# Input projection of a hybrid layer: three eighths of the row modulation and of the row split move to GpSimd

### What does this kernel compute?

```python
def modulate(h, shift, scale):
    return h * (1.0 + scale) + shift
...
    h = modulate(rms_norm(x, norm1_w), sh1, sc1)          # 2048 latent tokens x 1024
    hc = modulate(rms_norm(xc, norm1_w), csh1, csc1)      # 256 context tokens x 1024
    proj = h @ w_in
    ...
        kv_c = hc @ w_in[:, K_OFF:HY_OFF]
```

### Which lines change?

Blocks 0 to 4 of every part are modulated by VectorE and blocks 5 to 7 by GpSimd; ScalarE no longer modulates. ScalarE casts a part in two pieces, each after the engine that modulated it; VectorE subtracts blocks 0 to 4, GpSimd blocks 5 to 7, and a k job waits for both. The cast of the first weights comes ahead of the cast of part 0. The places of the later parts in the programs of the three engines are also changed, as the last hunks show.

```diff
--- before.py
+++ after.py
@@ -713,9 +713,10 @@
         w_hi = e.sem("s3_weights_high")
         w_lo = e.sem("s3_weights_low")
         mod_v = e.sem("s3_modulated_v")
-        mod_a = e.sem("s3_modulated_a")
+        mod_p = e.sem("s3_modulated_p")
         h_hi = e.sem("s3_rows_high")
-        lo = e.sem("s3_rows_low")
+        lo_v = e.sem("s3_rows_low_v")
+        lo_p = e.sem("s3_rows_low_p")
         mm = e.sem("s3_product")
         rd = e.sem("s3_product_read")
         aux = e.sem("s3_norm_and_swap_product")
@@ -737,8 +738,6 @@
                 return g.hcT[:, :, :], hch[:, :, :], hcl[:, :, :], 1
             cs = slice((n - 1) * 512, n * 512)
             return g.hT[:, :, cs], hh[:, :, cs], hl[:, :, cs], 0
-
-        by_vector = [5, 5, 4, 2, 2]
 
         def width(kind):
             return C if kind == "kc" else 512
@@ -792,7 +791,8 @@
                 if r == first_job[pc]:
                     pe.wait_ge(w_lo, pc + 1)
                 if kind in ("kc", "k"):
-                    pe.wait_ge(lo, part + 1)
+                    pe.wait_ge(lo_v, part + 1)
+                    pe.wait_ge(lo_p, part + 1)
                 bank(r)
                 if kind in ("kc", "vc"):
                     high, low, N = hch, hcl, C
@@ -859,18 +859,12 @@
                 act.wait_ge(ldw[n % 2], 16 * (n // 2 + 1))
                 act.copy(wh[:, n % 2, :, :], w[:, n % 2, :, :]).then_inc(w_hi, 1)
 
-            def modulate(n):
-                x, _, _, a = rows(n)
-                for k in range(by_vector[n], KT):
-                    ins = act.activation(x[:, k, :], x[:, k, :], ACT.Identity, bias=g.mods[:, a, k:k + 1],
-                                         scale=g.scale1[:, a, k:k + 1])
-                ins.then_inc(mod_a, 1)
-
             def rows_high(n):
                 x, high, _, _ = rows(n)
                 act.wait_ge(mod_v, n + 1)
-                act.wait_ge(mod_a, n + 1)
-                act.copy(high, x).then_inc(h_hi, 1)
+                act.copy(high[:, 0:5, :], x[:, 0:5, :]).then_inc(h_hi, 1)
+                act.wait_ge(mod_p, n + 1)
+                act.copy(high[:, 5:KT, :], x[:, 5:KT, :]).then_inc(h_hi, 1)
 
             def weigh(n):
                 kind, _, _ = qk[n]
@@ -897,12 +891,11 @@
                 dst = g.hy_dram[ct // 4].rearrange("(p q) c -> p q c", q=Q)[:, :, (ct % 4) * P:(ct % 4 + 1) * P]
                 act.dma_start(dst, z).then_inc(st_z, 16)
 
-            modulate(0)
+            weights_high(0)
             rows_high(0)
-            weights_high(0)
-            modulate(1)
             rows_high(1)
             act.wait_ge(zeroed, 1)
+            split = 2
             for job in jobs:
                 kind, ct, n = job
                 r = at[job]
@@ -929,10 +922,9 @@
                     if ct >= 7 and n == 0:
                         act.wait_ge(conv, ct - 6)
                     act.copy(u[:, 1 + n * 512:1 + (n + 1) * 512], mp[:, r % 4, :]).then_inc(rd, 1)
-                if kind == "vc" or (kind == "k" and n + 3 <= CH):
-                    part = 2 if kind == "vc" else n + 3
-                    modulate(part)
-                    rows_high(part)
+                if kind in ("vc", "v") and split <= CH:
+                    rows_high(split)
+                    split += 1
                 if r in split_at:
                     weights_high(split_at.index(r))
                 if kind == "h" and ct >= 7 and n == 2:
@@ -947,15 +939,15 @@
 
             def modulate(n):
                 x, _, _, a = rows(n)
-                for k in range(by_vector[n]):
+                for k in range(5):
                     ins = ve.tensor_scalar(x[:, k, :], x[:, k, :], g.scale1[:, a, k:k + 1], g.mods[:, a, k:k + 1],
                                            ALU.mult, ALU.add)
                 ins.then_inc(mod_v, 1)
 
             def rows_low(n):
                 x, high, low, _ = rows(n)
-                ve.wait_ge(h_hi, n + 1)
-                ve.tensor_tensor(low, x, high.bitcast(F32), ALU.subtract).then_inc(lo, 1)
+                ve.wait_ge(h_hi, 2 * n + 1)
+                ve.tensor_tensor(low[:, 0:5, :], x[:, 0:5, :], high[:, 0:5, :].bitcast(F32), ALU.subtract).then_inc(lo_v, 1)
 
             def weights_low(n):
                 ve.wait_ge(w_hi, n + 1)
@@ -993,14 +985,12 @@
             weights_low(0)
             modulate(2)
             rows_low(1)
-            rotate(0)
-            rows_low(2)
-            modulate(3)
-            modulate(4)
-            for n in range(1, NQ):
+            for n in range(NQ):
+                rotate(n)
+                if n + 3 <= CH:
+                    modulate(n + 3)
                 if n + 2 <= CH:
                     rows_low(n + 2)
-                rotate(n)
                 for m in range(1, 4):
                     if (n + 1 < NQ and at[qk[n]] <= split_at[m] < at[qk[n + 1]]) or (n == NQ - 1 and split_at[m] >= at[qk[n]]):
                         if split_at[m] < at[hy[0]]:
@@ -1025,6 +1015,23 @@
 
         @block.gpsimd
         def _(pool):
+            def modulate(n):
+                x, _, _, a = rows(n)
+                for k in range(5, KT):
+                    ins = pool.tensor_scalar(x[:, k, :], x[:, k, :], g.scale1[:, a, k:k + 1], g.mods[:, a, k:k + 1],
+                                             ALU.mult, ALU.add)
+                ins.then_inc(mod_p, 1)
+
+            def rows_low(n):
+                x, high, low, _ = rows(n)
+                pool.wait_ge(h_hi, 2 * n + 2)
+                pool.tensor_tensor(low[:, 5:KT, :], x[:, 5:KT, :], high[:, 5:KT, :].bitcast(F32), ALU.subtract).then_inc(lo_p, 1)
+
+            modulate(0)
+            modulate(1)
+            rows_low(0)
+            modulate(2)
+            rows_low(1)
             for n, (kind, ct, c) in enumerate(qk):
                 N = width(kind)
                 pool.wait_ge(rotd, n + 1)
@@ -1038,6 +1045,10 @@
                     else:
                         dst = g.kc_dram[:, h, :]
                     pool.dma_start(dst, src).then_inc(st_q[n % 2], 16)
+                if n + 3 <= CH:
+                    modulate(n + 3)
+                if n + 2 <= CH:
+                    rows_low(n + 2)
             for b in range(2):
                 pool.wait_ge(st_q[b], 32 * ((NQ - b + 1) // 2))
 
```

### What does the profiler show before the change?

One profiled execution on the slowest core, in us unless ns is written; L12 is line 12 of the kernel. 1 busy time (PEld: TensorE's weight loads), 2 busy tenths in 40 slices (PEclk: granted clock), 3 DMA queues, 4 the chain that ended last, 5 costly groups with the idle time before them and its releaser, 6 DMA issues. The chain is left out here.

```text
span 2589.1 us, 42851 instructions
## 1 busy us (share of the span) xinstructions
PE 2258.3 (87%) x15061; PEld 1537.9 (59%) x15062; DVE 1354.9 (52%) x2313; ACT 1138.5 (44%) x2057; POOL 504.5 (19%) x844
## 2 busy tenths in 40 slices
PE   4896999999869998579999999829899999888997
PEld 1434777888646665346666666626565666555664
DVE  4644786323225554345555555336556766555773
ACT  2645422222134443245554545225455655455662
POOL 1652011000010110001222222232222122222211
PEclk8998999999979998689999999859999999999999
DMA  4994122221293442502222112349886998787993
GB/s 155 337 299 131 56 53 73 82 65 49 59 227 90 112 108 61 158 25 70 74 74 74 57 54 66 114 156 321 267 291 229 359 307 266 252 254 239 309 307 111
DMA packets 241121, 413.61 MB, mean 160 GB/s; under 512 B 25364, under 2 KB 128668, under 8 KB 235924
## 3 DMA queue, kind: packets, MB, share of 16 engines
q1 hardware_dynamic: 162757, 337.65, 39.1%
q0 software_dynamic: 18608, 44.71, 7.4%
q10 hardware_dynamic: 59616, 29.38, 4.2%
HBM read 344.44 MB, written 76.85 MB: 163 GB/s over the span
## 5 line engine op out<-in xcount | busy, mean ns | idle before, releaser
L804 PE MATMUL ps_proj<-sb_hTh,sb_winh 128*128 128x512 f32 x576 | 233.9, 406 | 5.4 <-DVE sb_hTl L958 2.7
L2486 PE MATMUL ps_byp<-sb_w,sb_gT 128*128 128x512 f32 x512 | 232.8, 597 | 2.3 <-ACT sb_gT L2295 2.3
L806 PE MATMUL ps_proj<-sb_hTh,sb_winl 128*128 128x512 f32 x576 | 225.3, 391 | 0.0
L805 PE MATMUL ps_proj<-sb_hTl,sb_winh 128*128 128x512 f32 x576 | 224.9, 391 | 0.0
L1936 DVE CUSTOM_DVE_ANT_0 sb_lead<-ps_S,sb_mask 128x640 f32<-128x640 f32 x128 | 105.1, 821 | 125.8 <-PE ps_S L1760 125.8
L1855 ACT ACTIVATE sb_lead<-sb_lead,sb_nm 128x640 f32<-128x640 f32 x128 | 106.2, 830 | 116.6 <-DVE sb_nm L1940 116.6
L1758 PE MATMUL ps_S<-sb_kT,sb_qb 64*128 64x256 f32 x256 | 95.8, 457 | 69.8 <-DVE sb_mx L1936 51.9
L2486 PEld LDWEIGHTS ps_byp<-sb_w,sb_gT 128*128 128x128 f32 x512 | 92.1, 190 | 95.9 <-issue 91.8
L804 PEld LDWEIGHTS ps_proj<-sb_hTh,sb_winh 128*128 128x128 f32 x576 | 108.7, 189 | 33.4 <-issue 4.1
L1849 ACT COPY sb_lead<-ps_PT 128x512 f32<-128x512 f32 x160 | 89.3, 580 | 85.1 <-PE ps_PT L1749 85.1
L1760 PE MATMUL ps_S<-sb_kT,sb_qb 64*128 64x384 f32 x256 | 125.9, 574 | 0.0
(11 more groups left out here) (312 smaller groups left out, 5440.8 us busy)
## 6 DMA issues: line engine op xcount, KB each, us to landing
sb_lead<-in_exp_w SPq DMA_DIRECT2D x32, 2048.0 KB, 12.2
sb_w<-in_exp_w SPq DMA_DIRECT2D x32, 2048.0 KB
sb_raw<-in_exp_w SPq DMA_DIRECT2D x32, 2048.0 KB
sb_ada<-in_ada_w SPq DMA_DIRECT2D x16, 1536.0 KB
scr_filt<-sb_fout ACTq DMA_DIRECT2D x128, 128.0 KB, 4.2
sb_yh<-scr_filt SPq DMA_DIRECT2D x64, 256.0 KB, 4.9
scr_hy_in<-sb_hcT ACTq DMA_DIRECT2D x12, 1024.0 KB, 5.3
sb_win<-in_w_in SPq DMA_DIRECT2D x9, 1024.0 KB
```

What stands on the lines that cost most here:

```text
L804: pe.matmul(mp[:, r % 4, 0:N], a, high[:, k, :], start=(k == 0), stop=False)
L805: pe.matmul(mp[:, r % 4, 0:N], a, low[:, k, :], start=False, stop=False)
L806: ins = pe.matmul(mp[:, r % 4, 0:N], b, high[:, k, :], start=False, stop=(k == KT - 1))
L2486: ins = pe.matmul(yp[:, part, :], gT[:, f, :], w2[par][:, f, part * 512:(part + 1) * 512], start=(f == 0), stop=(f == FT - 1), skip_group_ ...
```

### What were the times without the change?

| | before |
|---|---|
| median of three executions | 2596.22 us (2590.85 to 2597.31) |
| profiled execution, its own time | 2590.85 us |
| profiled execution, span | 2589.1 us |
| TensorE busy / VectorE / ScalarE / GpSimd, share of the span | 87% / 52% / 44% / 19% |
| stretch 240 to 256 us: TensorE busy of 16.00 us, granted clock | 13.33 us, 1.00 |
| stretch 256 to 272 us | 15.98 us, 0.89 |
| stretch 272 to 288 us | 16.00 us, 1.00 |
| stretch 400 to 700 us: TensorE busy of 300.00 us | 295.23 us |

### What was expected?

TensorE was taken to bound the projection stage, so delayed k products delay the end. Delays of 2.6 + 4 + 9 + 5 = 20.6 us on about 2596 us gave 2617 us, range 2606 to 2630; slower 0.90.

### Did it help?

Change in run time: +1.4%.

The changed kernel took 2631.56 us in the median of four executions (2626.27 to 2636.11) against 2596.42 us (2590.85 to 2597.31): ratio 1.0139, 95% interval 1.0110 to 1.0169. It is slower, as forecast, but by 35.1 us instead of 20.8, and just outside the range of 2606 to 2630 us. The profiled execution spans 2622.0 us (before 2589.1), 32.9 us more.

| | before | after | difference |
|---|---|---|---|
| stage begins at | 222.2 us | 229.2 us | +7.0, in code that the change leaves alone |
| stage, to its last product matmul | 474.8 us (to 697.0) | 502.6 us (to 731.8) | **+27.8** |
| from there to the end of the span | 1892.1 us | 1890.2 us | -1.9 |

What follows compares the result with a forecast made beforehand.

Steps and rivals of the forecast that it cites:

- Taking the modulation off ScalarE: Projection stage: ScalarE no longer modulates, which frees an engine that TensorE is not waiting for; no gain counted.
- The four delays: Projection stage: later start and longer waits for second, third and fourth chunk, 2.6 + 4 + 9 + 5 = 20.6 us, none given back.
- start and first chunk: Stage start: five eighths of the context cast and subtraction, 1.2 and 1.4 us, stand ahead of the low weights: +2.6 us.
- second chunk: After the context's rotation: GpSimd's store, three modulations and subtractions, 7.8 us, replace VectorE's whole subtraction, about 4.6 us: about +4 us.
- third: Third chunk, subtracted after the first's rotation: some 14.5 us chain against 6.5 us of TensorE work; +8 us, about 1 of clock.
- fourth: Fourth chunk: same chain without the modulation, about 10.6 us against 6.5 of TensorE work: +4 us and 1 us of clock.
- the chain behind a rotation: Third chunk: root 1.9 us, reciprocal 3.34, multiply 0.7, then GpSimd's 7.8 at 1.30 a block and its store: some 14.5 us.
- The clock: Third and fourth chunk: about 1 us of lower clock each, since the product after the 2.69 us wait took 7.4, not 6.5.

### Why was the prediction right in direction and too small?

**The main cause.** The change puts VectorE's subtraction of the third and of the fourth latent chunk behind the rotation of an earlier k product, which waits for a root that ScalarE issues only after the next k product; and it puts the modulation of the following chunk ahead of the subtraction of the second and of the third. At the start ScalarE casts the context rows only behind the first weights, so that their subtraction stands in the way of the weights'. TensorE runs out of work meanwhile: the third chunk's cast had ended at 274.9 us, its subtraction began at 295.0, and TensorE waited 9.03 us for it. Shown by parts: with the old order and the new split of the work the kernel took 2599.59 us, 0.16% over the kernel before; with the new order and GpSimd kept out 2616.29 us, 0.83% over; both together 2631.56 us, 1.39% over. Where the chunks are prepared, from the start of the projection stage to the end of the first q product, that is 0.7, 19.9 and 27.9 us. The order brings most of it. The sharing costs next to nothing in the old order, where GpSimd works ahead of need, and much at the places where the change puts it: the two together are 7.3 us more than their sum, and moving GpSimd's work alone ahead of its stores made the stage 16.3 us shorter.

**Taking the modulation off ScalarE.** The forecast said that this frees an engine that TensorE is not waiting for. Right: TensorE was waiting for VectorE's subtraction, and with the split alone the stage was no shorter (477.1 against 474.8 us).

**The four delays.** The forecast named a later start and longer waits for the second, third and fourth chunk. Named rightly, each too small. Measured on TensorE from the end of one k product to the end of the next, in the two profiles: start and first chunk +5.2 us (forecast +2.6), second chunk +5.7 (+4), third +10.8 (+9), fourth +6.2 (+5). They sum to 27.9 us against the 20.6 forecast.

**The step that failed** is the overlap of the two engines' shares. The forecast took GpSimd's three modulations and one subtraction as the chain behind a rotation, at 1.30 us a block for both, 7.8 us, and put VectorE's share, which should run alongside, at nothing. Two things were wrong in it. GpSimd was quicker: 2.26 us for three modulations and 3.40 us for the subtraction. And the shares did not run alongside: while GpSimd worked, one VectorE modulation stood for 6.25 us instead of 0.54, so that VectorE's modulation took 8.07 us and ended only after GpSimd's subtraction; VectorE's own 2.81 us came on top, 10.8 us in all. That is as much as both shares one after the other (VectorE's undisturbed 2.37 and 2.81, GpSimd's 2.26 and 3.40):

```profile
288.71 2.26 POOL L1021 TENSOR_SCALAR sb_hT<-sb_hT,sb_scale,sb_mods 128x512 f32<-128x512 f32 x3
290.95 3.40 POOL L1028 TENSOR_TENSOR sb_hTl<-sb_hT,sb_hTh 128x1536 fp32r<-128x1536 f32 x1
...
287.02 8.07 DVE L943 TENSOR_SCALAR sb_hT<-sb_hT,sb_scale,sb_mods 128x512 f32<-128x512 f32 x5
295.02 2.81 DVE L950 TENSOR_TENSOR sb_hTl<-sb_hT,sb_hTh 128x2560 fp32r<-128x2560 f32 x1
```

At the fourth chunk, with no modulation left in the chain, GpSimd was the later one: VectorE's subtraction ended at 313.7 us, GpSimd's took 4.58 us beside it instead of 3.40 and ended at 317.0, and TensorE started at 317.1.

That the long modulation is GpSimd's doing and not the price of the instruction is shown twice: with GpSimd's work moved ahead the same five modulations took 2.37 us and the stage was 16.3 us shorter; with GpSimd's blocks given to VectorE at the same places the stage was 8.9 us shorter, though VectorE then did all the work. The Trainium skill, SBUF — State Buffer, section "Who interferes with whom", states that VectorE's `tensor_scalar` can contend with GpSimd for the SBUF port pair that the two share, and that whoever issues first gets the pair for the whole instruction while the other "fully blocks". The trace agrees as to the blocking: the one instruction ends at 294.64 us, 0.3 us after GpSimd's last row. As to who comes first it does not bear this out: by the recorded starts VectorE's instruction came first both times (288.39 against GpSimd's 288.71, and 265.02 against 265.25 at the second chunk), and it was the one held up.

**An error that offset part of it.** For the third chunk the forecast gave TensorE 6.5 us of work during the chain, half of a stretch with a k and a v product; it had 7.7 us (281.2 to 288.9). The chain took 16.7 us from the end of the second chunk's product instead of 14.5. So the wait of 9.03 us came nearer to the forecast 8 than the chain did, by luck.

**The start.** The forecast charged 2.6 us for the cast and subtraction of five eighths of the context rows ahead of the weights' subtraction. That was right, but the weights' subtraction itself took 3.90 us instead of 2.29 beside GpSimd, so the first product came 4.2 us later, and the first chunk's k product waited another 0.98 us for VectorE's subtraction. With only the start put back the weights took 2.28 us and the first product came 2.2 us sooner; the stage of that one execution was 2.3 us shorter than that of the changed kernel's execution at a like clock, and no shorter than that of the other.

**The clock.** One microsecond of lower clock was forecast at each of the two new waits. The stretches right after the waits of 8.54, 9.03 and 4.37 us show it (columns: stretch, length, then busy time and instructions of TensorE, its weight loads, VectorE, ScalarE and GpSimd, then the granted clock, DMA share and GB/s):

```profile
274.00:282.00 8.00, 8.00 (x31) 6.48 (x32) 1.80 (x3) 1.67 (x3) 0.00 (x0) 0.80 0.01 2
...
298.00:306.00 8.00, 8.00 (x31) 6.49 (x32) 1.72 (x3) 1.70 (x3) 0.00 (x0) 0.81 0.00 0
...
317.00:325.00 8.00, 7.88 (x30) 6.37 (x31) 1.26 (x2) 0.52 (x1) 0.01 (x1) 0.79 0.00 0
```

After these idle times TensorE is granted a mean of 0.8 for these 8 us, part of them at the lower of its two levels. A k product after such a wait took 7.3 us (273.97 to 281.24); one at a granted clock of 1.00, with GpSimd moved out of the way, 5.8 us. So the term is 1.5 us, and up to 2.7 in other executions, where the product took 8.5 us. It is new only at the third and fourth chunk: the product after the 2.69 us wait of the kernel before took 7.4 us too. The length of the wait does not settle it alone: with GpSimd moved out of the way the clock was 0.80 after a wait of 2.91 us and 1.00 after one of 3.33 us.

**The rest.** The projection stage accounts for 27.8 us of 35.1. The profiled execution also began the stage 7.0 us later, in code that is unchanged; over eight profiles of these kernels that point lay anywhere between 222.2 and 237.7 us. A second measurement of the changed kernel gave 2628.98 us, and a stage 30.4 us longer than before. What of the last few microseconds belongs to the change stays open.

### What carries over to other kernels?

When work moves to another engine, follow its new place in the program before its price: here work that had been done ahead of need was put behind a wait that depends on the product just before the one it feeds, and that cost 19.9 us where the chunks are prepared, while the move to another engine in the old order cost 0.7. Before two engines share a tile's elementwise work, look for a stretch in which both already run, and at whether one's instructions grow there: VectorE with all eight blocks needed 8.1 us where VectorE with five and GpSimd with three needed 10.8. Price such a chain as the sum of both shares (10.8 us here), unless the trace shows them overlapping.

### What did the runs show of the hardware?

A VectorE modulation of 128x512 that takes 0.54 us stood for 6.25 us while GpSimd ran four instructions one after the other (three modulations and a subtraction); it did not get in between them. The next modulation, right behind, took 0.53 us. Instructions with two SBUF inputs are held too, in either direction: VectorE's subtraction of the weights took 3.90 us instead of 2.29, GpSimd's of three blocks 4.58 us in the fourth chunk instead of 3.40, and in that stretch a VectorE multiply of 128x512 (L973) took 3.31 us instead of 0.68:

```profile
310.92 2.82 DVE L950 TENSOR_TENSOR sb_hTl<-sb_hT,sb_hTh 128x2560 fp32r<-128x2560 f32 x1
313.66 0.68 DVE L972 TENSOR_TENSOR sb_rope_or_conv<-ps_paux,sb_fwd 128x512 f32<-128x512 f32 x1
314.26 3.31 DVE L973 TENSOR_TENSOR sb_rope_or_conv<-sb_rope_or_conv,sb_fwd 128x512 f32<-128x512 f32 x1
...
312.43 4.58 POOL L1028 TENSOR_TENSOR sb_hTl<-sb_hT,sb_hTh 128x1536 fp32r<-128x1536 f32 x1
```

The multiply ahead of it (L972), with one input from PSUM, kept its 0.68 us beside GpSimd.
